# Attention by pairs of heads, products over both column halves, and a rearranged lead-in to two mixers

**Profile.** One profiled execution on the slowest core, in us unless ns is written; L12 is line 12 of the kernel. 1 busy time (PEld: TensorE's weight loads), 2 busy tenths in 40 slices (PEclk: granted clock), 3 DMA queues, 4 the chain that ended last, 5 costly groups with the idle time before them and its releaser, 6 DMA issues.

```text
span 3000.4 us, 35621 instructions
## 1 busy us (share of the span) xinstructions
PE 2903.0 (97%) x13730; PEld 2402.4 (80%) x13730; DVE 1543.2 (51%) x2213; ACT 847.9 (28%) x954; POOL 256.7 (9%) x111
## 2 busy tenths in 40 slices
PE   4999989999999999999999999999999999999999
PEld 3888878778888888887778788888888878878887
DVE  6654646856623465355595654355433456544232
ACT  3221233333212232122323321243212245432121
POOL 1000005510000000000361000000000013100000
PEclk9999999999999999999999999999999999999999
DMA  5543523124622245253221452332222221122222
GB/s 224 196 168 131 191 104 98 63 74 144 223 78 103 94 163 201 98 203 138 79 69 43 153 211 98 112 121 77 102 101 84 102 88 43 57 95 108 79 100 81
DMA packets 61626, 352.25 MB, mean 117 GB/s; under 512 B 7634, under 2 KB 8018, under 8 KB 34004
## 3 DMA queue, kind: packets, MB, share of 16 engines
q1 hardware_dynamic: 60436, 348.95, 32.5%
q10 hardware_dynamic: 1088, 1.97, 0.4%
HBM read 346.83 MB, written 2.10 MB: 116 GB/s over the span
## 4 chain that ended last, share of the span: by engine, by line
PE 88%; DVE 6%; DVEq 2%; ACT 1%; issue 1%; POOL 0%; DMA 0%; SPq 0%; ACTq 0%; POOLq 0%
PE bank L300 28%; PE bank L301 27%; PE bank L302 27%; DVE m_m L1357 2%; PE bank L976 2%; DVEq L1356 2%; PE bank L308 1%; PE bank L966 1%; ACT m_wH L277 1%; PE bank L295 0%; DVE m_masks L1361 0%; DVE m_wL L270 0%; DVE m_hL L429 0%; DVE m_guL L1092 0%; POOL m_wL L255 0%
## 5 line engine op out<-in xcount | busy, mean ns | idle before, releaser
L300 PE MATMUL bank<-m_hH,m_wH 128*128 128x512 f32 x2464 | 968.3, 393 | 14.5 <-DVE m_hL L429 11.2
L301 PE MATMUL bank<-m_hL,m_wH 128*128 128x512 f32 x2464 | 961.6, 390 | 0.0
L302 PE MATMUL bank<-m_hH,m_wL 128*128 128x512 f32 x2464 | 961.5, 390 | 0.0
L270 DVE TENSOR_TENSOR m_wL<-m_wraw,m_wH 128x2048 fp32r<-128x2048 f32 (+2 forms) x186 | 464.3, 2496 | 590.1 <-ACT m_wH L277 590.1
L277 ACT ACTIVATE m_wH<-m_wraw 128x2048 fp32r<-128x2048 f32 (+3 forms) x238 | 465.2, 1955 | 906.2 <-PE bank L302 905.1
L300 PEld LDWEIGHTS bank<-m_hH,m_wH 128*128 128x128 f32 x2464 | 464.1, 188 | 117.6 <-issue 19.9
L302 PEld LDWEIGHTS bank<-m_hH,m_wL 128*128 128x128 f32 x2464 | 464.2, 188 | 97.6
L301 PEld LDWEIGHTS bank<-m_hL,m_wH 128*128 128x128 f32 x2464 | 464.3, 188 | 94.1 <-issue 0.2
L300 PE MATMUL bank<-m_guH,m_wH 128*128 128x512 f32 x1248 | 494.4, 396 | 1.5 <-DVE m_guL L1092 1.5
L302 PE MATMUL bank<-m_guH,m_wL 128*128 128x512 f32 x1248 | 487.3, 390 | 0.0
L301 PE MATMUL bank<-m_guL,m_wH 128*128 128x512 f32 x1248 | 487.2, 390 | 0.0
(11 more groups left out here) (261 smaller groups left out, 2114.7 us busy)
## 6 DMA issues: line engine op xcount, KB each, us to landing
m_wraw<-in_ffn_in SPq DMA_DIRECT2D x132, 1024.0 KB, 4.9
m_mod_w<-in_ada_w SPq DMA_DIRECT2D x144, 512.0 KB, 4.4
m_wraw<-in_ffn_out_a SPq DMA_DIRECT2D x24, 1536.0 KB, 8.0
m_wraw<-in_mix SPq DMA_DIRECT2D x32, 1024.0 KB, 4.8
m_wraw<-in_ffn_out_b SPq DMA_DIRECT2D x24, 1280.0 KB, 5.8
m_wraw<-in_mix SPq DMA_DIRECT2D x24, 512.0 KB, 3.6
m_mod_big<-in_ada_w SPq DMA_DIRECT2D x4, 2048.0 KB, 17.6
m_x<-in_x SPq DMA_DIRECT2D x1, 2048.0 KB, 9.4
```

The source lines that it names most:

```text
L270: nc.vector.tensor_tensor(m.wL[:, j, 0:size], m.wraw[:, j, 0:size], f(m.wH[:, j, 0:size]), ALU.subtract).then_inc(s.low, 1)
L300: nc.tensor.matmul(out, a[0], b[0], start=first, stop=False)
L301: nc.tensor.matmul(out, a[0], b[1], start=False, stop=False)
L302: return nc.tensor.matmul(out, a[1], b[0], start=False, stop=last)
```

**Old kernel.**

| | before |
|---|---|
| median of three runs, us | 2997.05 |
| range of the runs, us | 2996.25 to 2997.68 |
| profiled execution, its own time, us | 3001.99 |
| span in its profile, us | 3000.4 |
| TensorE matmul busy | 2903.0 us, 97% |
| TensorE weight load busy | 2402.4 us, 80% |
| VectorE busy | 1543.2 us, 51% |
| ScalarE busy | 847.9 us, 28% |
| GpSimd busy | 256.7 us, 9% |

**Reference program.**

```python
def token_mix(h, cos, sin, w_in, sgu_w, sgu_b, w_out):
    p = h @ w_in
    u, va = gelu(p[..., OFF_SGU_U:OFF_SGU_V]), gelu(p[..., OFF_SGU_V:OFF_Q])
    a_out = chunked_sgu(u, va, sgu_w, sgu_b)            # u * (w @ va + b): the gated half
    ...                                                 # q, k, qi, ki rotated, v, wi cut from p
    b_out = dsa_attention(q, k, v, qi, ki, wi)
    return jnp.concatenate([a_out, b_out], axis=-1) @ w_out

def one_block(args):                                    # of dsa_attention: 128 queries
    logits = relu(einsum('bqhd,bsd->bqhs', qib, ki_f))  # four index heads
    score = where(causal, einsum('bqh,bqhs->bqs', wib, logits), -inf)
    _, idx = lax.top_k(score, top_k)                    # 128 keys per query
    ...
    p = softmax(s)                                      # scores over the kept keys, eight heads
    return einsum('bhqk,bqkhd->bqhd', p, vg)
```

**Modification.** Attention takes two heads in a step. The product's operands change places: the values of a head are the weights, the transposed probabilities of 128 queries stream, and the two heads of a pair write the lower and the upper 64 partitions of one bank. The result is already transposed, so `out` goes. The inverse sums are spread over partitions by small matmuls into bank 7, and normalizing is one product with them. The output groups use bank 6 alone.

```diff
+    WOVEN = (4, 1, 1, 2, 2, 2, 2, 1, 1, 1, 1, 2, 2, 2, 2, 2, 2, 2)
...
-                mm = nc.tensor.matmul(m.bank[i % 2][:, h * HD:(h + 1) * HD], m.pT[:, n % 3, b * P:(b + 1) * P],
-                                      self.value(h, b), start=(b == 0), stop=(b == tiles - 1))
+                for e in range(2):
+                    n = 2 * j + e
+                    mm = nc.tensor.matmul(m.bank[i % 2][HD * e:HD * (e + 1), d * P:(d + 1) * P], self.value(n % HEADS, b),
+                                          m.pT[:, n % 4, b * P:(b + 1) * P], start=(b == 0), stop=(b == tiles - 1))
...
-                for d in range(4):
-                    mm = nc.tensor.transpose(m.bank[i % 2][:, d * P:(d + 1) * P], m.bn[:, i % 2, d * P:(d + 1) * P], m.ident)
-                mm.then_inc(s.bt, 1)
...
+        def spread(i):
+            pe.wait_ge(s.rv, i + 1)
+            if i >= 1:
+                pe.wait_ge(s.rsc, i)
+            for h in range(HEADS):
+                mm = nc.tensor.matmul(m.bank[7][HD * (h % 2):HD * (h % 2 + 1), h // 2 * P:(h // 2 + 1) * P],
+                                      m.rinv[:, i * HEADS + h:i * HEADS + h + 1].to_broadcast([P, HD]), m.ident,
+                                      start=True, stop=True)
...
+        for j in range(self.N + 2):
+            if j < self.N:
+                scores(j)
+            for g in range(self.groups[j], self.groups[j + 1]):
+                if j < self.N + 1:
+                    self.pe_group(pe, nc, m, s, g)
+            if 1 <= j <= self.N:
+                turn(j - 1)
+            if self.last(j - 1) is not None:
+                spread(self.last(j - 1))
+            if j >= 2:
+                product(j - 2)
+        for g in range(self.groups[self.N + 1], self.groups[self.N + 2]):
+            self.pe_group(pe, nc, m, s, g)
...
-        if k == 0 and d >= 2:
-            pe.wait_ge(s.y, 4 + self.y0 + d - 1)
+        if k == 0 and d >= 1:
+            pe.wait_ge(s.y, 4 + self.y0 + d)
...
-        mm = pe_3(nc, m.bank[6 + d % 2][:], w, (m.guH[:, k], m.guL[:, k]), k == 0, k == 3)
+        mm = pe_3(nc, m.bank[6][:], w, (m.guH[:, k], m.guL[:, k]), k == 0, k == 3)
```

```diff
         for k in range(KD):
             proj.pe_first(pe, s, k)
-            for slot, at, bank in ((0, HD, 0), (1, 0, 2), (1, P, 3)):
...
+            tile(k, 0, HD, 0, 2)
+            tile(k, 1, 0, 2, 1)
+        for k in range(KD):
+            tile(k, 1, P, 3, 1)
...
-        pool_low(pool, nc, m, s, u + L_MIX + 2, 2, UNIT)
+        pool.wait_ge(s.low, u + L_MIX + 5)
+        pool_unit(pool, nc, m, s, u + L_MIX + 3, UNIT)
...
-        self.norms[1].dve_apply(dve, nc, m, s, hH, hL, scale, self.shift(3))
+        self.norms[1].dve_apply(dve, nc, m, s, hH, hL, scale, self.shift(3), u + L_MIX + 2)
...
+            if i > 1:
+                rounds(1, 1)
...
-            nc.vector.tensor_tensor(m.ra[:], m.u[:, g], m.bank[4 + g][:], ALU.mult).then_inc(s.ao, 1)
-            dve_split(dve, nc, m.ra[:], m.guH[:, g], m.guL[:, g]).then_inc(s.left, 1)
+            nc.vector.tensor_tensor(m.bank[4 + g][:], m.u[:, g], m.bank[4 + g][:], ALU.mult).then_inc(s.gm, 1)
+        for g in range(4):
+            dve.wait_ge(s.gh, g + 1)
+            nc.vector.tensor_tensor(m.guL[:, g], m.bank[4 + g][:], f(m.guH[:, g]), ALU.subtract).then_inc(s.left, 1)
```

More of the change, by code:

```diff
@@ L137, in memory @@
     m.acc2 = at("acc2", 36 * K, [T])
[L139 to L142, removed]
+    m.sm = at("sm", 16 * K, [4, T])
+    m.p = at("p", 24 * K, [4, T])
+    m.pT = at("pT", 32 * K, [4, T])
+    m.rs = at("rs", 40 * K, [T])
+    m.bn = at("bn", 42 * K, [2, T])
     m.mn = at("mn", 46 * K, [32])
@@ L918 @@
 class Attention:
-    N = TT * HEADS
-    EXTRA = {0: 2, 1: 2, 32: 1, 33: 1, 34: 1, 35: 2, 36: 2}
+    N = TT * HEADS // 2
+    PAIRS = HEADS // 2
+    WOVEN = (4, 1, 1, 2, 2, 2, 2, 1, 1, 1, 1, 2, 2, 2, 2, 2, 2, 2)
     def __init__(self, head, value, parts, u, y0, ev):
@@ L926, in __init__, with tiles_done @@
         self.groups = [0]
-        for n in range(self.N + 5):
-            here = self.EXTRA.get(n, n % 2 if n < HEADS else int(n % 4 != 1))
+        for here in self.WOVEN:
             self.groups.append(self.groups[-1] + here)
[L930 to L940, removed]
+        assert self.groups[-1] == 4 * KD and len(self.WOVEN) == self.N + 2
+    def tiles_done(self, j):
+        return range(self.groups[j] // 4, self.groups[j + 1] // 4) if 0 <= j < self.N + 2 else ()
     def of(self, n):
@@ L944, in of, with last, scores @@
         return q, k, mask, tiles * P, tiles, scale
+    def last(self, j):
+        return j // self.PAIRS if 0 <= j < self.N and j % self.PAIRS == self.PAIRS - 1 else None
     def pe(self, pe, nc, m, s):
[L947 to L954, removed]
+        def scores(j):
+            if j >= 1:
+                pe.wait_ge(s.sm, 2 * j)
+            if j < self.PAIRS:
+                pe.wait_ge(s.parts, self.parts(2 * j))
+            two = [(m.bank[4 + e][:, 0:self.of(2 * j + e)[3]],) + self.of(2 * j + e)[:2] for e in range(2)]
@@ L955, in scores, with turn @@
             for mm in pe_3_of_two(nc, two):
                 mm.then_inc(s.sc, 1)
[L958 to L961, removed]
+        def turn(j):
+            if j == 0:
                 pe.wait_ge(s.ev, self.ev)
-            if n >= 2:
-                pe.wait_ge(s.pc, n - 1)
-            for b in range(tiles):
-                mm = nc.tensor.transpose(m.bank[2 + n % 2][:, b * P:(b + 1) * P], m.p[:, n % 3, b * P:(b + 1) * P], m.ident)
-            mm.then_inc(s.tr, 1)
@@ L969, in product @@
[L969 to L975, removed]
-                mm = nc.tensor.matmul(m.bank[i % 2][:, h * HD:(h + 1) * HD], m.pT[:, n % 3, b * P:(b + 1) * P],
-                                      self.value(h, b), start=(b == 0), stop=(b == tiles - 1))
-            mm.then_inc(s.av, 1)
[L980 to L983, removed]
-                for d in range(4):
-                    mm = nc.tensor.transpose(m.bank[i % 2][:, d * P:(d + 1) * P], m.bn[:, i % 2, d * P:(d + 1) * P], m.ident)
-                mm.then_inc(s.bt, 1)
@@ L987, in pe @@
[L987 to L990, removed]
+            for e in range(2):
+                n = 2 * j + e
+                pe.wait_ge(s.ex, n + 1)
+                if j >= 1:
+                    pe.wait_ge(s.pc, n - 1)
+                for b in range(self.of(n)[4]):
+                    mm = nc.tensor.transpose(m.bank[2 + e][:, b * P:(b + 1) * P], m.p[:, n % 4, b * P:(b + 1) * P], m.ident)
+                mm.then_inc(s.tr, 1)
@@ new lines, in spread, with product @@
+        def spread(i):
[6 more added lines that the diff above has]
+                                      start=True, stop=True)
+            mm.then_inc(s.rsp, 1)
+        def product(j):
+            i, d = j // self.PAIRS, j % self.PAIRS
+            tiles = self.of(2 * j)[4]
+            if d == 0 and i >= 2:
+                pe.wait_ge(s.on, i - 1)
+            pe.wait_ge(s.pc, 2 * j + 2)
+            for b in range(tiles):
+                for e in range(2):
+                    n = 2 * j + e
+                    mm = nc.tensor.matmul(m.bank[i % 2][HD * e:HD * (e + 1), d * P:(d + 1) * P], self.value(n % HEADS, b),
+                                          m.pT[:, n % 4, b * P:(b + 1) * P], start=(b == 0), stop=(b == tiles - 1))
+            mm.then_inc(s.av, 1)
@@ L1009, in mask @@
             dve.wait_ge(s.sc, n + 1)
-            if n >= 3:
-                dve.wait_ge(s.ex, n - 2)
-            nc.vector.tensor_tensor_reduce(out=m.sm[:, n % 3, 0:w], in0=m.bank[4 + n % 2][:, 0:w], in1=mask,
+            if n >= 4:
+                dve.wait_ge(s.ex, n - 3)
+            nc.vector.tensor_tensor_reduce(out=m.sm[:, n % 4, 0:w], in0=m.bank[4 + n % 2][:, 0:w], in1=mask,
                                            scale=-scale * HD ** -0.5, scalar=BIG, op0=ALU.add, op1=ALU.min,
@@ L1019, in copy @@
             dve.wait_ge(s.tr, n + 1)
[L1020 to L1042, removed]
+            if n >= 4:
+                dve.wait_ge(s.av, n // 2 - 1)
+            nc.vector.tensor_copy(m.pT[:, n % 4, 0:w], m.bank[2 + n % 2][:, 0:w]).then_inc(s.pc, 1)
@@ new lines, in inverse, with normalize, low @@
+        def inverse(i):
+            at = slice(i * HEADS, (i + 1) * HEADS)
+            dve.wait_ge(s.ex, HEADS * (i + 1))
+            nc.vector.reciprocal(m.rinv[:, at], m.sums[:, at]).then_inc(s.rv, 1)
+        def normalize(i):
+            dve.wait_ge(s.av, self.PAIRS * (i + 1))
+            dve.wait_ge(s.rsc, i + 1)
+            nc.vector.tensor_tensor(m.bn[:, i % 2], m.bank[i % 2][:], m.rs[:], ALU.mult).then_inc(s.on, 1)
+        def low(i):
+            dve.wait_ge(s.ch, i + 1)
+            nc.vector.tensor_tensor(m.guL[:, 4:8, i * P:(i + 1) * P], m.bn[:, i % 2].rearrange("p (d t) -> p d t", d=4),
+                                    f(m.guH[:, 4:8, i * P:(i + 1) * P]), ALU.subtract).then_inc(s.cl, 1)
@@ L1044, in update @@
         def update(d):
```

(91 more changed lines are left out.)

**Predicted.** TensorE, busy for 97% of the span, was taken to bound the kernel. About 17 us ahead of attention and 6 us inside it sum to 23 us, giving 2974 us, range 2959 to 2993.

**Effect.** The edit hardly moved the run time (-0.44%).

| | before | after |
|---|---|---|
| median, us | 2997.05 | 2984.77 |
| range of five runs, us | 2996.25 to 3002.42 | 2983.25 to 2986.1 |
| profiled execution, span, us | 3000.4 | 2983.2 |

The ratio of after to before is 0.9956, with a 95% interval of 0.9944 to 0.9968: about 12 us faster by the medians, inside the range of the forecast, and a little over half of the 23 us that its sum gave.

A forecast was written before the change was run, and what follows sets the result against it.

The forecast's parts named there:

- The lead-in: Ahead of attention in the two layers' mixers: TensorE's waits for GpSimd's low part and VectorE's gated half go, together about 17 us.
- 5.5 us waits for GpSimd's low part: TensorE's waits for the third unit, once per layer's mixer, 11.1 us in all; should vanish, 13 us with slow clock behind.
- the waits for the gated half: Ahead of attention, TensorE's waits of 3.1 and 1.5 us for VectorE's gated half; they were to go, giving 4 us.
- The column halves: In attention's products, two heads on different column halves share time; 160 instructions lose half of 17 us per mixer.
- The way to a slower kernel: In attention, column halves don't run together: each mixer loses about 11 us, time 3012 us; chance of slower 0.12.
- Attention was to gain 2 us in each mixer: Inside attention, products, transposes, spreads, tail and small waits together gain about 2 us in each of three mixers, 6 in all.
- the tail: At attention's end, normalize, high and low run after the last update: four pieces of about 0.69 us, some 3 us exposed.
- The steps themselves: Attention without its tail: cheaper products and no output transposes, less spreads and small waits; 5 us a mixer assumed.
- the products: In attention, 160 product instructions, 128 columns streamed each, lose half of 17 us per mixer if column halves run together.
- the output's transposes: In attention, the 16 transposes of the output go, 1.7 us.
- the spreads: In attention, 64 added spread instructions cost about 3.5 us, or 7 us if column halves don't run together.
- small waits: In attention, waits for the single output bank, called small and given no size, within a gain of about 2 us per mixer.

**Why the forecast of 2974 us held in its range, and which steps of it missed.**

The forecast was faster, 2974 us with 2959 to 2993; measured were 2984.77 us. Main cause of the measured outcome: the changes ahead of attention in the two layers' mixers gained 25.7 us when made alone (2973.9 us against 2999.55), and the new attention, made alone, cost 10.9 us (3010.42 us). That cost lies at attention's end: with the order of operations there turned round and nothing else changed, the whole change took 2966.73 us, 18.0 us less.

- **The lead-in was to give 17 us; it gave 25.7.** The mechanism was right: both 5.5 us waits for GpSimd's low part vanished, with about 1.5 us of slow clock behind each. The term was sized too small. The sum left out another GpSimd wait of 1.6 us in each layer, which also went. It also set nothing for the clock behind the waits for the gated half: in the kernel before, nine matmuls at the head of attention started about 0.43 us apart instead of 0.23. The old attention itself, first scores to second half of the output product, fell from 66.87 to 64.43 us when only the lead-in was changed. About 2 us of the excess stay unexplained, less than the 2.5 us by which two medians of the kernel before differ (2997.05 and 2999.55 us).
- **The column halves were to run together; they do.** The two halves of a pair of product instructions start 0.007 us apart. Sixteen of them, of 128 columns each, take 1.02 us, 0.064 us each, where 64 columns on the whole array took 0.105. Spreading a tile's inverse sums over the partitions takes 0.92 us, so 3.7 us in a mixer where 3.5 were assumed. The way to a slower kernel (no sharing, 3012 us) did not come about.
- **Attention was to gain 2 us in each mixer; it lost 3.6.** This is the step that failed, and the term is the tail, the last normalize, high and low with nothing left to cover them: "some 3 us exposed". The order was foreseen, its price was not. TensorE stood 4.2 us, because the last low part took 2.04 us and not 0.69 while GpSimd worked on the next unit; with the last high part made earlier, so that GpSimd came behind the low part, it stood 2.8 us, about what had been counted. The matmuls behind the wait then ran at the lower clock: the second half of the output product took 18.25 us instead of 16.65 in the first mixer. With VectorE's and ScalarE's order at the end turned round, nothing else changed, the kernel took 2966.73 us, 18.0 us less or 6 us a mixer, where 9 us in all had been counted as the tail's cost.
- **The steps themselves gained less than the 5 us a mixer assumed.** With the tail mended, the new attention was 7.2 us better than the old one in all, 2.4 us a mixer. The term sized wrong is the products: they were to lose half of 17 us, 8.5 us in a mixer, and lost 5.6 in the first mixer (16.4 to 10.9 us). Half the old price holds inside a block, the product instructions of one step, where pairs follow each other after 0.109 us, but not at its ends, which cost 2.1 us more in all; why they cost that was not tested. The other terms came close: the output's transposes gave 1.5 us for 1.7, the spreads cost 3.7 for 3.5, and the waits for the single output bank were 1.5 us a mixer, where the sum leaves 1.7 for its "small waits".

The two errors, 9 us too little for the lead-in and about 17 too much for attention, partly cancel: that the time fell inside the range is in part luck.

**What to carry to other kernels.**

When operations are taken out of the end of a stage, list what used to run under its last dependent chain, and walk that chain engine by engine in program order; here the order at the end cost 6 us a mixer, more than twice the 2.4 us that the new attention was worth without it. Price a wait on TensorE with the slow matmuls that can come behind it, both when it goes and when it comes: they came behind the wait of 4.2 us in all three mixers, and behind one of 2.8 us in two of three. Price an operation at the end of a chain with what the other engines do at that moment, and not by its duration elsewhere.

**What the runs showed of the hardware that was not expected.**

- The same VectorE subtraction of 128x512 from SBUF took 0.68 us inside attention and 2.04 us at its end, while a GpSimd subtraction of 2.34 us ran that had started 0.85 us ahead of it; done before GpSimd started it took 0.69 us.
- Behind a TensorE wait of 4.18 us the clock was at half for some 3.5 us in the first mixer. In the kernel before, the same followed waits of 1.54 and 0.73 us with only six short score matmuls between them. Behind a single wait of 0.59, 0.79 or 1.62 us it stayed at full; behind waits of 2.8 us, with the last high part made earlier, it fell in two mixers and stayed in one. So the length of a wait alone did not decide it in these runs.
- Instructions of the product on alternate column halves start 0.007 us apart and go in pairs 0.109 us apart, as far apart as transposes of 128 columns on the whole array. From the last pair of a step to the next operation it is 0.2 us.
